# Two transformer blocks in one kernel: x loaded and transposed in four quarters, a convolution input taken earlier, banded softmax scaling moved to ScalarE, and a sum of squares computed from a split operand

## The edit

x is loaded in four quarters of 256 columns, the first ahead of the first weight unit. PE transposes two chunks before the first product; query steps 1 to 6 are each followed by the transposes of the next chunk. The sum of squares of a head's output is made by two float32r matmuls, of the high and the low part of the squares; ACT makes the high part, DVE the low one after its first row maximum of the next head, and the matmuls and the reciprocal root move from t = 1 to t = 2. XR is taken while the last head's probabilities are being multiplied. In the banded attention ACT scales the probabilities. Three semaphores are merged into others, which changes no order.

```diff
-            def load_x(half):
...
+            def load_x(part):
+                own = slice(part * 2 * P, (part + 1) * 2 * P)
+                sp.dma_start(XTOK[:, :, own], x[:, own].rearrange("(t p) d -> p t d", p=P)
+                             ).then_inc(S_[f"x_landed{part}"], 16)
+
+            load_x(0)
             load("qkv", 0, 0, cols(w["w_in"], 0))
-            load_x(0)
-            load_x(1)
+            for part in range(1, 4):
+                load_x(part)
...
-                if e % 4 == 0:
-                    pe.wait_ge(S_[f"x_landed{e // 4}"], 16)
+                if e % 2 == 0:
+                    pe.wait_ge(S_[f"x_landed{e // 2}"], 16)
...
-                    if t == 1 and late_stat:
+                    if t == 2 and late_stat:
                         late_stat()
...
-            for e in range(4):
+            for e in range(2):
                 x_transposed(e)
             queries0, keys0 = from_h("qkv", 0, 0, cut_of("n1")), from_h("qkv", 0, 1)
             for e in range(DC):
                 run(queries0, 3)
-                if e < 4:
-                    x_transposed(e + 4)
+                if 1 <= e < 7:
+                    x_transposed(e + 1)
                 if e >= 3:
                     run(keys0, 3)
...
             def out_stat1(h, n):
 
-                pe.wait_ge(S_["a_o_sq"], h + 1)
-                stat("a", n, ones[:], M1["SQ"][:, 2, :])
+                pe.wait_ge(S_["a_o_sq"], 3 * h + 3)
+                pe.wait_ge(S_["a_stat_free"], n)
+                mm(STAT[:], onesr[:], M1["OSH"][:], start=True, stop=False)
+                mm(STAT[:], onesr[:], M1["OSL"][:], start=False, stop=True).then_inc(S_["a_stat"], 1)
...
-                    if t == 1 and h:
+                    if t == 2 and h:
                         rsqrt_stat("a", 3 * h + 1, 1.0 / P, M1["RQ"][:, 2, :])
...
                 A(M1["SQ"][:, 2, :], M1["OR"][:], ACT.Square).then_inc(S_["a_o_sq"], 1)
+                act.wait_ge(S_["a_o_sq"], 3 * h + 1)
+                A(M1["OSH"][:], M1["SQ"][:, 2, :], ACT.Copy).then_inc(S_["a_o_sq"], 1)
...
+                def scale_probs(i):
+                    act.wait_ge(S_["f_inverse"], 4 * h + i + 1)
+                    at, wide = KIND_SWA.offset(i), (i + 1 - KIND_SWA.first(i)) * P
+                    for part in range(2):
+                        p = M2["PR"][:, part, at:at + wide]
+                        last = A(p, p, ACT.Copy, scale=RS[:, 2 * i + part:2 * i + part + 1])
+                    last.then_inc(S_["f_probs"], 1)
...
+                    if t in (3, 5, 7):
+                        scale_probs(i - 1)
+                scale_probs(NB - 1)
...
+                        if t == 0 and second:
+                            second()
...
+            def conv_take(unit):
+                take(*unit, lambda bank: V.tensor_tensor(XR[:, 3:S + 3], bank[:], RSTD[:], ALU.mult))
+
...
+                    if n == 1 and last:
+                        own.mark(V.memset(XR[:, 0:3], 0.0))
+                        conv_take(("first", 0, 0))
...
+            def out_sq_lo1(h):
+                dve.wait_ge(S_["a_o_sq"], 3 * h + 2)
+                V.tensor_tensor(M1["OSL"][:], M1["SQ"][:, 2, :], M1["OSH"][:].bitcast(F32), ALU.subtract
+                                ).then_inc(S_["a_o_sq"], 1)
...
-                take(*unit, lambda bank: V.tensor_tensor(XR[:, 3:S + 3], bank[:], RSTD[:], ALU.mult))
+                if n:
+                    conv_take(unit)
...
-                    return scale_probs(M2, KIND_SWA, i, two)
+                    return V.reciprocal(RS[:, 2 * i:2 * i + 2], two)
```

More of the change, by code:

```diff
@@ L231, in program @@
         ones = sb("ones", [P, P])
+        onesr = sb("onesr", [P, P], F32R)
         ABOVER = sb("ABOVER", [P, P], F32R)
@@ L306, in attention_memory @@
                 m["OR"] = sb(tag + "OR", [P, S])
+                m["OSH"], m["OSL"] = sb(tag + "OSH", [P, S], F32R), sb(tag + "OSL", [P, S], F32R)
             return m
@@ L467, in _ @@
             sp.wait_ge(*once("brow_rows"))
-            sp.dma_start(scr, BROW[:]).then_inc(S_["brow_stored"], 16)
-            sp.wait_ge(S_["brow_stored"], 16)
+            sp.dma_start(scr, BROW[:]).then_inc(S_["brow_then_mem"], 16)
+            sp.wait_ge(S_["brow_then_mem"], 16)
             for h in range(2):
@@ L588, in clear_keys @@
             def clear_keys(tag, M, zeros):
-                nc.gpsimd.memset(zeros, 0.0).then_inc(S_[tag + "_zeros"], 1)
-                pool.wait_ge(S_[tag + "_zeros"], 1)
+                nc.gpsimd.memset(zeros, 0.0).then_inc(S_["zeros"], 1)
+                pool.wait_ge(S_["zeros"], {"a": 1, "f": 2}[tag])
                 for part in range(2):
@@ L1040, in mem_transposed @@
                 if m == 0:
-                    pe.wait_ge(S_["mem_landed"], 16)
+                    pe.wait_ge(S_["brow_then_mem"], 32)
                 if m >= 2:
@@ L1247, in _ @@
                 if e == 3:
-                    act.wait_ge(S_["x_landed0"], 16)
-                    act.wait_ge(S_["x_landed1"], 16)
+                    for part in range(4):
+                        act.wait_ge(S_[f"x_landed{part}"], 16)
                 if e in (3, 4, 5, 7):
@@ L1665, in probs_lo, with softmax @@
                                 M["TH"][:, n % 2, 0:wide].bitcast(F32), ALU.subtract).then_inc(S_[tag + "_pt_lo"], 1)
-            def softmax(tag, M, kind, h, row_max, v_lo, combine, between=None):
+            def softmax(tag, M, kind, h, row_max, v_lo, combine, between=None, done="_probs", second=None):
                 for i in range(NB):
@@ L1678, in softmax @@
                         dve.wait_ge(S_[tag + "_exp"], h * 8 + 2 * i)
-                        combine(i - 1).then_inc(S_[tag + "_probs"], 1)
+                        combine(i - 1).then_inc(S_[tag + done], 1)
                     if between:
@@ L1682, in softmax @@
                 dve.wait_ge(S_[tag + "_exp"], h * 8 + 8)
-                combine(NB - 1).then_inc(S_[tag + "_probs"], 1)
+                combine(NB - 1).then_inc(S_[tag + done], 1)
             V.memset(TAB[BUCKETS:BUCKETS + 1, :, :], MASKED).then_inc(once("tab_masked")[0], 1)
@@ L1700, in _ @@
             own.link(V.tensor_copy(identr[:], ident[:]))
+            dve.wait_ge(*once("ones_made"))
+            own.link(V.tensor_copy(onesr[:], ones[:]))
             dve.wait_ge(*once("gain_done"))
@@ L1828, in head1 @@
                 dve.wait_ge(S_[f"bias_landed{h % 2}"], 16 * (h // 2 + 1))
-                softmax("a", M1, KIND1, h, row_max1, v_lo1, combine1, between)
+                softmax("a", M1, KIND1, h, row_max1, v_lo1, combine1, between,
+                        second=(lambda: out_sq_lo1(h - 1)) if h else None)
                 if not last:
@@ L1849, in head1 @@
                     decay_ratio()
+                if last:
+                    out_sq_lo1(h)
+            def out_sq_lo1(h):
+                dve.wait_ge(S_["a_o_sq"], 3 * h + 2)
+                V.tensor_tensor(M1["OSL"][:], M1["SQ"][:, 2, :], M1["OSH"][:].bitcast(F32), ALU.subtract
+                                ).then_inc(S_["a_o_sq"], 1)
             def out_norm1(h, n):
                 dve.wait_ge(S_["a_root"], n)
-                dve.wait_ge(S_["a_o_sq"], h + 1)
+                dve.wait_ge(S_["a_o_sq"], 3 * h + 3)
                 V.scalar_tensor_tensor(M1["OR"][:], M1["OR"][:], small[:, SUBL:SUBL + 1], M1["RQ"][:, 2, :],
@@ L1929, in _ @@
             dve.wait_ge(S_["a_qk_lo"], 32)
-            own.link(V.memset(XR[:, 0:3], 0.0))
+            own.wait()
             conv1(0, ("first", 0, 0))
@@ L2166, in between @@
                         take(*conv_unit(h + 1, 0), scaled(CB))
-                softmax("f", M2, KIND_SWA, h + 4, row_max_sink, None, normalise, between)
+                softmax("f", M2, KIND_SWA, h + 4, row_max_sink, None, normalise, between, done="_inverse")
                 for n in range(8):
```

7 lines of the change are left out of this document (3 added, 4 removed).

## The computation

```python
h = rmsnorm(x, norm_mix_g)                  # x: 512 x 1024
proj = h @ w_in                             # queries, keys, values, xr, ...
attn = p[:, :, 0] - lam * p[:, :, 1]        # block one, per head
out = rmsnorm(attn @ v, subln_g) * (1 - lambda_init)   # mean of squares over a head's 128 columns
xc = conv_b + sum(xpad[:, tap:tap + S] * conv_w[tap] for tap in range(4))   # recurrence's first step
p = exp(logits - m); denom = p.sum(-1) + exp(sink - m); p = p / denom       # banded attention
```

## Baseline

| what | value |
|---|---|
| median of 2 runs | 1940.17 us |
| the profiled execution's own time | 1940.35 us |
| its span in the trace | 1938.5 us |
| PE busy | 1902.3 us (98%) |
| DVE busy | 992.3 us (51%) |
| ACT busy | 520.1 us (27%) |
| POOL busy | 1272.0 us (66%) |
| moved by DMA | 177.38 MB, 92 GB/s |

### Profiler output for the unedited kernel

How to read it: one execution, slowest core, us unless ns; L and a number is a source line. 1 busy time by engine, 2 the same in 40 slices (tenths; PEclk the granted TensorE clock), 3 DMA queues, 4 the chain that set the end, 5 groups by cost and what they waited for, 6 DMA issues and landing times.

```text
span 1938.5 us, 23277 instructions
## 1 busy us (share of the span) xinstructions
PE 1902.3 (98%) x8887; PEld 1569.8 (81%) x8887; DVE 992.3 (51%) x1507; ACT 520.1 (27%) x1037; POOL 1272.0 (66%) x1036
## 2 busy tenths in 40 slices
PE   8999999999999999999999999999999999999997
PEld 6777778888888888888888878888799888888886
DVE  5787768873452213147876784222665652123124
ACT  5666544331121102022345332111322211011012
POOL 5454469887777767677543446777787777677663
PEclk9999999999999999999999999999999999999999
DMA  5222123343333333333322322332533333333321
GB/s 169 75 77 68 47 71 103 93 120 98 95 92 97 98 98 98 98 98 95 79 56 66 87 61 77 98 98 71 152 104 108 94 98 95 97 93 98 97 82 60
DMA packets 341313, 177.38 MB, mean 92 GB/s; under 512 B 14469, under 2 KB 338219, under 8 KB 341204
## 3 DMA queue, kind: packets, MB, share of 16 engines
q1 hardware_dynamic: 338978, 173.14, 31.2%
q10 hardware_dynamic: 2226, 2.76, 0.7%
HBM read 173.75 MB, written 2.13 MB: 91 GB/s over the span
## 4 chain that ended last, share of the span: by engine, by line
PE 92%; DVE 5%; ACT 1%; issue 1%; DMA 0%; DVEq 0%; SPq 0%
PE bank L682 27%; PE bank L678 27%; PE bank L680 27%; PE bank L777 2%; PE bank L800 2%; PE bank L766 1%; PE bank L746 1%; PE bank L1030 1%; PE bank L1029 1%; PE bank L1031 1%; DVE aPR L1790 1%; PE bank L1095 1%; DVE aPR L1788 1%; PE bank L1115 1%; DMA XTOK<-in_x 0%
## 5 line engine op out<-in xcount | busy, mean ns | idle before, releaser
L618 POOL TENSOR_TENSOR WL<-RAW,WH 128x512 fp32r<-128x512 f32 (+2 forms) x662 | 900.8, 1381 | 27.6
L614 POOL TENSOR_SCALAR WH<-RAW 128x1024 fp32r<-128x1024 f32 (+3 forms) x331 | 361.7, 1093 | 609.1 <-PE bank L682 546.7
L678 PE MATMUL bank<-HH,WH 128*128 128x512 f32 x1560 | 616.9, 395 | 4.5 <-DVE XR L1873 4.5
L680 PE MATMUL bank<-HL,WH 128*128 128x512 f32 x1560 | 615.3, 394 | 0.0
L682 PE MATMUL bank<-HH,WL 128*128 128x512 f32 x1560 | 615.3, 394 | 0.0
L678 PEld LDWEIGHTS bank<-HH,WH 128*128 128x128 f32 x1560 | 293.9, 188 | 64.9 <-issue 9.5
L682 PEld LDWEIGHTS bank<-HH,WL 128*128 128x128 f32 x1560 | 293.8, 188 | 60.7 <-issue 3.4
L680 PEld LDWEIGHTS bank<-HL,WH 128*128 128x128 f32 x1560 | 293.9, 188 | 58.8 <-issue 3.1
L1950 DVE TENSOR_TENSOR X<-X,bank 128x512 f32<-128x512 f32 x80 | 54.9, 686 | 209.8 <-PE bank L682 209.8
L678 PE MATMUL bank<-UH,WH 128*128 128x512 f32 x256 | 99.6, 389 | 0.0
L680 PE MATMUL bank<-UL,WH 128*128 128x512 f32 x256 | 99.6, 389 | 0.0
(11 more groups left out here) (401 smaller groups left out, 3085.6 us busy)
## 6 DMA issues: line engine op xcount, KB each, us to landing
RAW<-in_w_in SPq DMA_DIRECT2D x107, 512.0 KB, 3.7
RAW<-in_w_up SPq DMA_DIRECT2D x32, 512.0 KB, 3.8
RAW<-in_w_down SPq DMA_DIRECT2D x32, 512.0 KB, 3.9
RAW<-in_w_ffn_gate SPq DMA_DIRECT2D x22, 512.0 KB, 3.7
RAW<-in_w_ffn_up SPq DMA_DIRECT2D x22, 512.0 KB, 3.7
RAW<-in_w_xkv SPq DMA_DIRECT2D x16, 512.0 KB, 3.8
RAW<-in_w_ffn_down SPq DMA_DIRECT2D x16, 512.0 KB, 3.9
RAW<-in_w_proj_attn SPq DMA_DIRECT2D x8, 512.0 KB, 3.8
```

The lines of the kernel that those rows point to most:

```text
L614: nc.gpsimd.tensor_scalar(WH[:, s, 0:k, :], RAW[:, s, 0:k, :], 1.0, 1.0, ALU.mult, ALU.mult).then_inc(S_[f"hi_made{s}"], 1)
L618: nc.gpsimd.tensor_tensor(WL[:, s, half, :], RAW[:, s, half, :], WH[:, s, half, :].bitcast(F32), ALU.subtract).then_inc(S_[f"unit_cut{s}"], 1)
L678: mm(psum[s][:, 0:n], WH[:, s, k, :], hi(k), start=(k == 0), stop=False)
L680: mm(psum[s][:, 0:n], WH[:, s, k, :], lo(k), start=False, stop=False)
```

## A guess before measuring

PE, busy 1902.3 of 1938.5 us, was taken as the bound, so only its waits count. 1940.35 + 8.8 (opening) - 2.8 (heads) - 3.9 (passage) - 2.3 (banded) = 1940.15 us; range 1933 to 1950.

## Measured

Change in run time: +0.26%.

The changed kernel takes 1944.87 us (median of 17 runs, 1943.4 to 1946.24) against 1939.88 us of the kernel before on the same chip: ratio 1.0026, 95% interval 1.0018 to 1.0033. It is 5.0 us slower, where no change was forecast. The profiled spans (one execution each, 1945.8 us here against a median of 1944.87) are 1944.0 and 1938.5 us, 5.5 apart.

The account below looks back on a forecast made before the run.

Parts of the forecast that it names:

- Opening: Start of the kernel: first product 2.1 us sooner, but six round trips put query step 7 at 30.8, +8.8 us.
- The six waits for HL: Opening: PE waits six times for the transposes' trip through ACT and DVE, 1.6 us each, or 0.9 with keys.
- three slow and three fast rounds: Opening: three rounds at half clock, 3.8 us each, and three at full clock, 2.9 us each.
- Heads: Sum of squares in block one's heads: two float32r matmuls save 0.40 us in each of seven heads, -2.8 us.
- Moving the root behind exponential t = 2 leaves `out_norm1` where it was: Heads: the sum ends 0.4 us sooner on PE but one score later, so the later root was given no cost.
- a 0.3, under the passage: Behind the last head: convolution taken 0.3 us late for copy and subtraction, between 0.4 gained and 0.9 lost.
- Passage: Last head to gates: PE's 4.53 us wait for XR goes, a 2.4 us wait before the gates comes, -3.9 us.
- a lower bound of 1.9: Passage: gain of only 1.9 us if the new wait also drops PE to half clock.
- Banded scaling: Banded attention: scalings move from DVE to ACT, three row-maximum waits totalling 3.3 us shrink by 0.76 each, -2.3 us.
- the opening is simply faster: Rival, opening: ACT and DVE stay ahead of PE, only the 2.1 us gain counts, 1929.3 us; chance 0.1.
- the low part collides with the cut: Slower rival, start of each head: DVE passes 1.0 us on to PE seven times, 1950 us; chance 0.15.
- The third rival: Heads and banded stage: the two moves of work to ACT bring nothing, 1945.3 us; chance 0.15.

Follow-up runs that it names:

- alone: The kernel before with only that part of the change: opening 1951.15 us, heads 1939.86, passage 1938.04, banded scaling 1937.59.
- the passage filled: The changed kernel with 11 output-projection matmuls ahead of the gates and the gate's bank taken in the last head: 1941.93 us, ratio 1.0011.
- the first experiment: The kernel before with only the new opening (load, transpose and wait lines): 1951.15 us, ratio 1.0058, span +11.5.

## Review

### Why the prediction was right and wrong, point by point

**Opening: mechanism right, term too small.** Forecast +8.8, measured +10.8 in the trace, +11.5 alone. The six waits for HL and their kind (1.65 without keys at the slow spacing, 0.96 with keys at the fast one, against 1.6 and 0.9, and one of 0.58 with keys at the slow spacing) are as forecast. So are three slow and three fast rounds, but that count is partly luck: the same opening shows step 7 anywhere from 31.60 to 33.53 in three traces. The sizes were not: step 1 of the queries came 0.75 late (the weights landed at 7.56, not 7.08; and the first product behind a wait is followed some 0.57 us later, not 0.43, as is one behind transposes without a wait, 21.69 to 22.27), three slow rounds took 12.25 instead of 11.4, three fast ones 9.07 instead of 8.7. Sum 0.75 + 0.85 + 0.37 = 1.97, and 30.8 + 1.97 = 32.77. In a slow round the missing 0.36 is 0.15 for the first product, 0.13 for transposes (1.05, where 3.68 / 4 was taken; a train of four has its last one's whole length in it), and 0.08 in handovers. Each was small; six rounds in a closed trip add them all.

**Heads: the step that failed.** Forecast -2.8, measured -0.9, alone -0.2. Seven heads were given the same 0.40; four have it. The prediction looked at the one place where the new DVE instruction stands, found the idle time, and was right there: OSL goes ahead of the cut. It did not look at what moves around it, and put three things at nothing. "Moving the root behind exponential t = 2 leaves `out_norm1` where it was" is the first: the norm stands 0.42 us for the root in heads 1 and 7, and in head 7 PE then waits 0.46 for a row maximum, a wait that is gone with the root at t = 1. In head 2 the shifted order puts AOL into a cut (0.68 to 1.79 us, and PE's wait of 0.79). And head 1 is paced by DVE, which the trace of before already showed: PE waits 0.74 there for a row maximum (row 71.12), so a shorter sum on PE only lengthens the wait. The wait of 0.2 for the scaling that the prediction gives to "each head" is there in five of the eight. At the end of head 7 there is no next score to hide copy and subtraction behind (0.5 of wait); for this the prediction did count a 0.3, under the passage.

**Passage: wait right, clock wrong.** The gates follow a wait of 2.53 us (forecast 2.4), 4.46 us nearer to the start of the last sum. Forecast -3.9, measured -2.35, alone -2.5. The term had a lower bound of 1.9 for just this case, the granted clock falling behind the new wait; the value taken left it out, although showed it behind the old one. Here the granted clock was 0.52 and 0.62 in the 4 us behind the wait, 1.7 us of the gain was lost again before the next unit's gates, and the passage filled gave 3.6 us in the trace where the wait is 2.5.

**Banded scaling: right.** Forecast -2.3; measured -2.0, alone -2.1 in the stage. The waits between 1060 and 1200 us fell from the 3.3 of the earlier trace rows to:

```profile
PE bank L803 <- DVE NMAX L1804: 1.3, 3, 0.5
```

**The rivals.** That the opening is simply faster falls with the first experiment; but half of its idea stands, since quarters with the old depth are about 0.9 us faster. That the low part collides with the cut falls as it was put: it arrives in time in the heads that were read. But DVE and the cut do hold each other up elsewhere. In the changed kernel, in head 2 and at the start of head 3:

```profile
122.95 1.79 DVE L1898 TENSOR_TENSOR AOL<-aOR,AOH 128x512 fp32r<-128x512 f32 x1
...
130.88 0.69 DVE L1886 TENSOR_TENSOR aOSL<-aSQ,aOSH 128x512 fp32r<-128x512 f32 x1 [0.20 <-ACT aOSH L1340]
131.05 2.94 POOL L621 TENSOR_TENSOR WL<-RAW,WH 128x512 fp32r<-128x512 f32 x2
```

OSL started first and kept its 0.69; the cut took 2.94 us, not the 2.53 of the earlier trace rows. AOL started second, inside a cut, and took 1.79 us instead of 0.68. The rule that the prediction quoted from the Trainium skill (SBUF — State Buffer, section on SBUF's two separate sides), that whichever starts first holds the pair for its whole instruction, agrees with both rows, where DVE's instruction reads two tensors from SBUF; the row of 1.50 that the prediction set beside it reads one, and per-partition factors. The third rival, that the moves to ACT bring nothing, forecast 1945.3, and the measured 1944.87 stands beside it by chance: the banded move brought its 2.0, and the number is made of an opening that is 2.0 dearer, heads that bring a third, and a passage that brings 1.55 less.

**The whole.** 2.0 + 1.9 + 1.55 + 0.3 = 5.75 is missing against a sum of -0.2, which is the +5.5 of the span. Three terms erred to the same side: each was taken at or near the middle or the good end of its own bounds. The time stayed inside the range, since the bounds had been carried into it, but "no change" was not what the rows supported: half clock for longer and a slow stretch behind the gates were both written down as possible, and the heads' full gain was taken without looking at the first and the last of them.

### What to carry to other kernels

Where one engine's product waits for its own transposes by way of two other engines, the number of chunks ahead is what counts: with one ahead a round took 3.0 to 4.1 us here, with four ahead and no wait 1.1 (14.92 to 16.05 in the kernel before), and a transfer in smaller pieces pays only if that depth is kept. A saving that repeats in every iteration should be checked in the first, the second and the last one, since there the order of the other engines, or the lack of later work, takes it back. A wait on TensorE may cost more than its length; where it can be filled with products that are ready, both parts go. And parts of one or two microseconds are better added from places inside their stages than from whole spans, which hold the luck of every other stage.

### What the hardware showed that was not expected

In the opening matmuls of 512 columns start 0.43 us apart up to 22.7 us and 0.23 apart from 24 us on, but the profile's PEclk stands at 1.00 in both. The changed kernel:

```profile
10.00:13.00 3.00, 2.99 (x8) 2.31 (x9) 0.44 (x1) 0.00 (x0) 1.18 (x1) 1.00 1.13 352
```

Behind the passage's wait the same spacing of 0.43 comes with a PEclk of 0.50. In the passage filled, whose clock had been up at 15.35 and fell again, the column does show it at 0.43 spacing:

```profile
18.00:21.00 3.00, 2.61 (x8) 2.24 (x9) 0.84 (x2) 0.60 (x3) 2.91 (x4) 0.50 1.05 310
```

So before the clock's first rise the slow level has to be read from the spacing of the matmuls, not from that column. The second surprise is the stretch behind the gates: a wait of 2.5 us was followed by the 1.2 GHz level for some 3 us in four kernels of five, and it cost 1.7 us in the changed one.
